# Nesting of the token halves and the three split products in the full-width weight loops

## The diff under test

In `products` the two loops change places: the token half is now the outer loop, and the three products of a k-tile the inner one. The six matmuls and their operands stay the same; the `start` and `stop` flags depend on the same conditions as before.

```diff
-    for part, moved in ((0, 0), (0, 1), (1, 0)):
-        lhs = core.w_hl[:, slot.ring, part, w_tile * P:(w_tile + 1) * P]
-        for b, (t0, n) in enumerate(halves(phase.cols)):
-            out = core.psum[:, 2 * slot.out_pair + b if slot.bank is None else slot.bank, 0:n]
+    for b, (t0, n) in enumerate(halves(phase.cols)):
+        out = core.psum[:, 2 * slot.out_pair + b if slot.bank is None else slot.bank, 0:n]
+        for part, moved in ((0, 0), (0, 1), (1, 0)):
+            lhs = core.w_hl[:, slot.ring, part, w_tile * P:(w_tile + 1) * P]
             op = pe.matmul(out, lhs, moving[:, moved, kt, t0:t0 + n], start=first and part + moved == 0,
                            stop=last and part == 1)
     return op
```

## The program it belongs to

```python
h = concatenate([meta, x])                                  # 528 tokens x 1024
for layer in range(2):
    h = h + 0.5 * rms_norm(swiglu(rms_norm(h, nw[0]), w_gate, w_up, w_down), nw[1])
    mix = (even_mixer if layer % 2 == 0 else odd_mixer)(rms_norm(h, nw[2]), ...)   # x @ w_in ... @ w_out
    h = h + rms_norm(mix, nw[3])
    h = h + 0.5 * rms_norm(swiglu(rms_norm(h, nw[4]), ...), nw[5])
return h[:, 16:]
# swiglu(x, g, u, d) = (silu(x @ g) * (x @ u)) @ d, with 2816 inner features
```

## The kernel as it stood

| quantity | value |
|---|---|
| time, median of 3 runs | 2332.25 us |
| profiled execution: time / span in the trace | 2325.14 us / 2323.4 us |
| TensorE matmuls busy | 2229.5 us, 96%, 16224 matmuls |
| TensorE weight loads busy | 2084.2 us, 90%, 16224 loads |
| VectorE / ScalarE / GpSimd busy | 1045.3 / 765.8 / 210.9 us |
| chain that ended last | PE 90%, of it psum L572 71% and psum L584 8% of the span |
| granted TensorE clock, mean | 0.976 |

### Profiler output for the unedited kernel

The page is one execution under the profiler, slowest core; times in us unless marked ns, Lnnn a source line. Parts: engine busy times, 40 slices in busy tenths (PEclk is TensorE's granted clock), DMA queues, the critical chain, the costliest instruction groups (busy, mean ns, idle before and its releaser), DMA issues.

```text
span 2323.4 us, 39009 instructions
## 1 busy us (share of the span) xinstructions
PE 2229.5 (96%) x16224; PEld 2084.2 (90%) x16224; DVE 1045.3 (45%) x1448; ACT 765.8 (33%) x1216; POOL 210.9 (9%) x224
## 2 busy tenths in 40 slices
PE   7999999999879989999999999999999999999997
PEld 6999999889759989999999999999998788888885
DVE  5444421766454455444315544421763346444313
ACT  3322222446422343222223322222452454232321
POOL 2000000200053030000002000000200031000001
PEclk9999999999979989999999999999999999999997
DMA  3333332322100022333321333332232122333330
GB/s 100 106 90 90 103 101 68 88 72 56 47 1 1 10 73 85 89 89 93 112 84 46 100 90 90 101 101 73 62 91 64 40 71 73 99 90 98 113 87 36
DMA packets 347343, 179.16 MB, mean 77 GB/s; under 512 B 15657, under 2 KB 345680, under 8 KB 347246
## 3 DMA queue, kind: packets, MB, share of 16 engines
q1 hardware_dynamic: 346032, 175.30, 26.3%
q0 software_dynamic: 880, 2.34, 0.5%
q10 hardware_dynamic: 334, 0.14, 0.0%
HBM read 175.64 MB, written 2.12 MB: 77 GB/s over the span
## 4 chain that ended last, share of the span: by engine, by line
PE 90%; DVE 6%; ACT 2%; DMA 1%; issue 1%; POOL 0%; ACTq 0%; DVEq 0%; SPq 0%; POOLq 0%
PE psum L572 71%; PE psum L584 8%; DVE w_hl L504 1%; DVE h L1240 1%; PE psum L2027 1%; PE psum L2043 1%; PE psum L2041 1%; DVE x_hl L1249 1%; PE psum L1699 1%; PE psum L1680 1%; PE psum L631 1%; DMA stage<-even_w_in 1%; PE psum L2554 0%; ACT x_hl L1041 0%; PE psum L1713 0%
## 5 line engine op out<-in xcount | busy, mean ns | idle before, releaser
L572 PE MATMUL psum<-x_hl,w_hl 128*128 128x264 f32 (+1 forms) x9120 | 1244.7, 299 | 9.2 <-DVE x_hl L1203 3.9
L572 PEld LDWEIGHTS psum<-x_hl,w_hl 128*128 128x128 f32 x9120 | 1188.3, 189 | 65.4 <-issue 16.5
L504 DVE TENSOR_TENSOR w_hl<-stage,w_hl 128x1024 fp32r<-128x1024 f32 (+1 forms) x304 | 397.9, 1309 | 362.0 <-ACT w_hl L497 361.7
L572 PE MATMUL psum<-acts,w_hl 128*128 128x264 f32 (+1 forms) x2904 | 412.4, 304 | 0.0
L572 PEld LDWEIGHTS psum<-acts,w_hl 128*128 128x128 f32 x2904 | 388.3, 188 | 23.7
L497 ACT ACTIVATE w_hl<-stage 128x1024 fp32r<-128x1024 f32 (+1 forms) x304 | 338.2, 1113 | 191.4 <-PE psum L572 115.2
L1298 DVE TENSOR_TENSOR t_up<-psum,rinv 128x528 f32<-128x528 f32 (+1 forms) x88 | 61.9, 703 | 306.0 <-PE psum L572 306.0
L584 PE MATMUL psum<-x_hl,w_hl 128*128 128x264 f32 (+1 forms) x1344 | 183.4, 297 | 12.2 <-DVE w_hl L504 9.8
L584 PEld LDWEIGHTS psum<-x_hl,w_hl 128*128 128x128 f32 x1344 | 176.0, 199 | 16.9 <-DVE w_hl L504 11.8
L1091 ACT ACTIVATE acts<-t_up 128x528 f32 (+3 forms) x88 | 56.7, 644 | 400.9 <-DVE t_up L1301 400.9
L1292 DVE TENSOR_TENSOR t_gate<-psum,rinv 128x528 f32<-128x528 f32 (+1 forms) x88 | 61.8, 703 | 185.0 <-PE psum L572 184.9
(11 more groups left out here) (341 smaller groups left out, 1524.2 us busy)
## 6 DMA issues: line engine op xcount, KB each, us to landing
stage<-ffn_w_gate SPq DMA_DIRECT2D x88, 512.0 KB, 3.8
stage<-ffn_w_up SPq DMA_DIRECT2D x88, 512.0 KB, 3.8
stage<-ffn_w_down SPq DMA_DIRECT2D x64, 704.0 KB, 4.6
stage<-odd_w_in SPq DMA_DIRECT2D x24, 512.0 KB, 3.8
stage<-even_w_in SPq DMA_DIRECT2D x18, 512.0 KB, 3.8
stage<-even_w_out SPq DMA_DIRECT2D x8, 512.0 KB, 4.1
stage<-odd_w_out SPq DMA_DIRECT2D x8, 512.0 KB, 4.2
rows_x<-x SPq DMA_DIRECT2D x1, 2048.0 KB, 10.8
```

What stands on the lines that cost most here:

```text
L504: dve.tensor_tensor(weights(core.w_hl[:, slot.ring, 1, :], *kind), weights(core.stage[:, slot.stage, :], *kind), weights(core.w_hl[:, slot ...
L572: op = pe.matmul(out, lhs, moving[:, moved, kt, t0:t0 + n], start=first and part + moved == 0, stop=last and part == 1)
```

## On the chip

About level: a run takes 0.38% less time than it did.

The kernel after takes 2322.95 us, the median of eleven runs (2315.43 to 2325.63), against 2330.41 us before (2325.60 to 2334.57). The ratio is 0.9962, with a 95% interval of 0.9950 to 0.9975, so the change takes off some 9 us (6 to 12). The forecast was 2338 us, with a range of 2328 to 2347 us.

A forecast was written before the change was run, and what follows sets the result against it. The prediction took TensorE to bound the kernel where the change acts. From 2332 us with no cost of the order, 0.6 ns times 10,440 matmuls, some 6 us, led to 2338 us, range 2328 to 2347 us.

The forecast's parts named there:

- the pace of one matmul times 10,440: In the weight loops: time moves by the new order's effect on one matmul's pace, times the 10,440 matmuls of 264 columns.
- The part products: Slots said to have the new order already: 122.7 and 123.5 ns a matmul, against 121.6 ns in the old order.
- at most 1.1 ns a matmul: Upper limit, read from the part products, of what speaks against the new order: about 1.1 ns a matmul, or 11 us.
- the sign of the forecast: Whole kernel slower, at 2338 us; chance 0.45 for slower by over 0.2%, 0.40 for within 0.2%.
- The 147: Part-product matmuls following 283 in the old order; taken as new order, starting 122.7 ns apart against 121.6 ns.
- The 102: Further part-product matmuls, taken as new order, starting 123.5 ns apart.
- the boundaries between slots: Shorter part-product slots have more boundaries, which may explain about 0.5 ns a matmul, leaving 0.6 ns for the order.
- the other side: Rival for the whole kernel: 2332 us or a little less, down to 2326 us; faster by over 0.2% had chance 0.15.
- alternating banks: One reason for the faster side: banks taking turns cost something that the short part products hide; down to 2326 us.

## Review

### Why the prediction was wrong

The main cause of the result is the pace of TensorE in the full-width loops on the split activations, which hangs on the order in which the activations are read, together with where they lie in SBUF. With the halves as the outer loop a gate/up slot of 48 matmuls takes 5800 ns instead of 5840 ns, at the full granted clock in both. In the three full-width gate/up phases of the two traces that is 4.8 us; taken for all 8,064 matmuls on these activations it would be 6.7 us, and 0.5 us come from the down loops, of the 7.5 us between the medians (2330.41 and 2322.95 us).

*That TensorE bounds these loops, and that the time moves by the pace of one matmul times 10,440.* Right. TensorE was busy for the whole of each gate/up window before and after, its idle time ahead of the 264-column matmuls stayed (7.7 and 7.6 us), and the change of the pace, 5.3 us in the traces and 7.2 us at most, makes up most of the measured difference.

*That the part products, which had the new order already, show its pace: nothing says it is faster, and at most 1.1 ns a matmul speak against it.* This step failed, and with it the sign of the forecast. The new order took 0.83 ns less in gate/up (121.67 to 120.83 ns) and 0.2 ns less in down. The part products are the slots at the ends of the phases that take one token half at a time. Their weights run as in the new loop, but they do not have its order: they read one half, into one bank, through all 33 matmuls of a slot, while the new loop changes the half after every three. Nor has their order one pace: their slots, in one stage, run from 121.0 to 123.8 ns a matmul by their starts. The 147 from which the forecast took its 122.7 ns begin with two slots at 123.7 and 123.8 ns and go on at 121.8 and 121.6 ns, and after the change, which leaves them alone, the same four slots run at 121.8, 121.7, 123.8 and 123.8 ns. The 102 from which it took 123.5 ns hold a gap of 320 ns behind their first matmul; without it they run at 121.6 ns, the pace of the old order. A difference of 1 ns between two places of a kernel was read as the price of an order, while the same order has several paces.

*That 0.5 ns of it were owed to the boundaries between slots.* This failed as well. From the last matmul of an undisturbed slot to the first of the next the starts lie 120 ns apart in gate/up, no more than within a slot, and after the change the slots of 48 run faster than those of 66. The one matmul that a gate/up window of 80 us held less than a down window (660 and 661) was too coarse a base.

*That the other side, faster, would come from alternating banks and end at 2326 us at the least.* The direction came true, but the reason does not hold and the size fell short. With the banks in threes and the weights in the old order the kernel took 2335.08 us (1.0019 of the time before), a slot 5853 ns. With the banks taking turns and the weights in the new order it took 2330.88 us (1.0013), a gate/up slot 5840 ns as before. With the new sequence of activation reads and two weights exchanged it took 2321.01 us (0.9963), a slot 5800 ns as after the change. So the sequence of activation reads, with the banks bound to it, sets the pace. At either turn of the halves another order of the weights left the gaps between the starts in gate/up as they were, within 1 ns. The banks alone do not set it either: run in threes with the reads in another sequence they gave 5853 ns, and a wider layout changed the pace with the same banks.

Whether that sequence is shorter depends on where the reads lie. With the k-tiles of the activations 2176 instead of 2112 bytes apart, and the order as before, the kernel took 2323.99 us (0.9965), a slot 5813 ns instead of 5840, and the gaps repeated every two k-tiles instead of every four. With the new order on top it took 2325.73 us, a slot 5825 to 5835 ns, so that in gate/up the new order is then the slower one. A distance of 2112 bytes comes back to the same place modulo 256 bytes after four k-tiles, 2176 bytes after two, which fits the two repeats. A third case fits too. With the banks taking turns and the weights in the new order, some high and low reads had changed places. By the shapes of the tiles the low part of the gate/up input lies 16,896 bytes behind the high one, 66 times 256, and the gaps stayed as they were; in the down input it is 46,464 bytes, 181.5 times 256, and a slot took 8048 to 8059 ns instead of 8027. But these are fits of three cases, and in the third the weights had changed places too. Which part of TensorE's reading path waits, and whether the banks add to it, stays open, since each half had its own bank in every kernel.

### What to carry to other kernels

In this kernel, where TensorE runs without idle time, a few tenths of a per cent hang on the order of the reads and on the distance between tiles in SBUF together. A neighbouring loop did not foretell them, so try two or three orders and a small padding. Read the pace from a long window at full clock, or from the distance of the evictions, as well as from whole runs. A preference for an order need not carry over to another layout: here 64 bytes more between the k-tiles turned its sign in the gate/up loops.

### What the runs showed of the hardware

- The starts of matmuls in a steady loop repeat to a nanosecond or two from slot to slot and, for the kernel before, from run to run, with gaps of 115 to 130 ns for 264 columns in the gate/up loops of the kernels before and after.
- All of them lie above the bare time for the columns. Start to start it was 120.8 to 121.9 ns for 264 columns in the gate/up slots and 232.2 to 233.3 ns for 512 columns, against 110 and 213.3 ns at one column a clock of 2.4 GHz; where these loops run at 1.2 GHz, most gaps for 264 columns are 220 ns, which is one column a clock. The Trainium skill (TensorE: Matmul & The Clock Gate, section "Back-to-back issue gap") gives N / 2.4 + 2.5 ns for N columns, for an isolated gap at full clock. By that, as an estimate, it would be 112.5 and 215.8 ns. This case's loops are no isolated gaps but trains of float32r weight loads and matmuls, and they stand 8 to 9 and 16 to 18 ns above it, so here the measurement decides.
- The same instructions can have two paces. The 512-column slots took 5600 ns in seven traces and 5573 ns in one, each steady for the whole phase. Of four neighbouring slots of part products, which no edit touched, the first two ran at 123.7 to 123.9 ns a matmul and the last two at 121.6 to 121.9 ns in the three traces with the old order in the main loops; in the five traces with any other order the last two were the slow ones. So the order in the main loops seems to count for them as well; how is not shown.
- The stretch of the even mixer spreads most from one trace to the next: in eight traces 34 to 51 us of it ran at 1.2 GHz, where TensorE also has waits, and it took 341 to 350 us. Of the 7.7 us between two executions of the kernel before 5.6 lay there. Two profiled executions can hide a gain of 7 us in that way.
